# Gate rows summed and spread by TensorE, one whole reciprocal, and two modulation parts moved, in a two-block transformer kernel

**Profile.** The page is one execution under the profiler, slowest core; times in us unless marked ns, Lnnn a source line. Parts: engine busy times, 40 slices in busy tenths (PEclk is TensorE's granted clock), DMA queues, the critical chain, the costliest instruction groups (busy, mean ns, idle before and its releaser), DMA issues.

```text
span 1221.1 us, 20581 instructions
## 1 busy us (share of the span) xinstructions
PE 1154.0 (95%) x8864; PEld 930.8 (76%) x8864; DVE 606.3 (50%) x766; ACT 443.6 (36%) x530; POOL 52.8 (4%) x37
## 2 busy tenths in 40 slices
PE   6999999997989989999999999999798799999996
PEld 6999998997767749999999999888696544444443
DVE  5554456698544366545454662676585411111114
ACT  6343335642531136333334332665743211111112
POOL 0000000350032100000000000000000000000000
PEclk9999998998989999999999999999999699999999
DMA  9656565453655653656552442433155489999991
GB/s 344 206 181 197 174 198 163 139 171 105 241 215 176 238 189 131 198 173 199 177 189 88 138 148 95 138 104 104 38 171 208 173 330 423 423 421 422 422 422 57
DMA packets 119845, 254.30 MB, mean 208 GB/s; under 512 B 6097, under 2 KB 91361, under 8 KB 107234
## 3 DMA queue, kind: packets, MB, share of 16 engines
q1 hardware_dynamic: 116464, 248.53, 56.7%
q10 hardware_dynamic: 3314, 4.78, 1.1%
HBM read 252.24 MB, written 1.06 MB: 207 GB/s over the span
## 4 chain that ended last, share of the span: by engine, by line
PE 87%; DVE 8%; ACT 4%; issue 1%; DMA 0%; ACTq 0%; DVEq 0%
PE ps L637 51%; PE ps L618 33%; ACT arena L1282 2%; PE ps L625 1%; DVE ring_r L1765 1%; PE ps L1086 1%; DVE arena L2035 1%; DVE arena L1911 1%; ACT arena_r L1282 1%; ACT L1282 1%; DVE arena L1907 0%; DVE arena L1917 0%; DVE x L2196 0%; DVE arena L1914 0%; DMA cst<-in_consts 0%
## 5 line engine op out<-in xcount | busy, mean ns | idle before, releaser
L637 PE MATMUL ps<-hall_r,arena_r 128*128 128x256 f32 x1664 | 303.6, 283 | 2.7 <-DVE hall_r L1771 1.9
L1765 DVE TENSOR_TENSOR ring_r<-ring,arena_r 128x2048 fp32r<-128x2048 f32 x90 | 205.9, 2291 | 195.3 <-ACT arena_r L1282 193.1
L637 PE MATMUL ps<-arena_r 128*128 128x256 f32 (+1 forms) x1280 | 289.5, 321 | 6.0 <-DVE arena_r L2146 5.7
L637 PEld LDWEIGHTS ps<-hall_r,arena_r 128*128 128x128 f32 x1664 | 260.9, 191 | 5.1 <-issue 1.7
L637 PE MATMUL ps<-hall_r,ring_r 128*128 128x256 f32 x880 | 249.8, 284 | 0.0
L1282 ACT ACTIVATE arena_r<-ring 128x2048 fp32r<-128x2048 f32 x100 | 190.6, 1913 | 162.0 <-PE ps L637 152.5
L618 PE MATMUL ps<-arena 64*64 64x32 f32 (+10 forms) x2432 | 236.3, 309 | 3.7 <-issue 1.5
L637 PEld LDWEIGHTS ps<-arena_r 128*128 128x128 f32 x1280 | 211.8, 189 | 24.9 <-DVE arena_r L2146 6.1
L1282 ACT ACTIVATE arena<-ps 128x512 f32<-128x512 f32 (+4 forms) x146 | 85.7, 600 | 393.4 <-PE ps L637 210.2
L618 PEld LDWEIGHTS ps<-arena 128*64 128x64 f32 (+3 forms) x2432 | 148.1, 147 | 86.7 <-issue 75.5
L637 PEld LDWEIGHTS ps<-hall_r,ring_r 128*128 128x128 f32 x880 | 167.8, 191 | 0.9
(11 more groups left out here) (205 smaller groups left out, 933.4 us busy)
## 6 DMA issues: line engine op xcount, KB each, us to landing
ring<-in_w_in SPq DMA_DIRECT2D x35, 1024.0 KB, 5.1
ring<-in_w_exp_gate SPq DMA_DIRECT2D x32, 1024.0 KB, 11.9
arena<-in_w_exp_down SPq DMA_DIRECT2D x32, 1024.0 KB, 11.5
ring<-in_w_mod SPq DMA_DIRECT2D x24, 1024.0 KB, 5.6
ring<-in_ffn_gate SPq DMA_DIRECT2D x22, 1024.0 KB, 5.3
ring<-in_ffn_up SPq DMA_DIRECT2D x22, 1024.0 KB, 5.4
ring<-in_ffn_down SPq DMA_DIRECT2D x22, 1024.0 KB, 5.0
ring<-in_w_exp_up SPq DMA_DIRECT2D x16, 1024.0 KB, 14.4
```

The lines of the kernel that those rows point to most:

```text
L637: m = pe.matmul(out_, w[i], h[j], start=start and i + j == 0, stop=stop and j == 1, skip_group_check=group)
L1765: tt(lo(n), slot(n), hi(n), ALU.subtract).then_inc(S("w_lo"), 1)
```

**Starting point.**

- median of 3 runs: 1223.93 us (1223.85 to 1224.03)
- the profiled execution, its own time: 1223.93 us
- its span in the trace: 1221.1 us
- PE busy: 1154.0 us (95%)
- PE weight loads busy: 930.8 us (76%)
- VectorE busy: 606.3 us (50%)
- ScalarE busy: 443.6 us (36%)
- GpSimd busy: 52.8 us (4%)
- chain that ended last: PE 87%, VectorE 8%, ScalarE 4%
- mean granted clock of PE: 0.974

**Computes.**

```python
# first block
o_sb = stick_breaking_attention(q, k, v)
o_sb = rms_norm(o_sb, sb_out_norm.reshape(SB_HEADS, HEAD_DIM)).reshape(B, S, SB_WIDTH)
o_rw = rwkv7_time_mix(rw_in, ...)          # chunked recurrence, needs a 64x64 triangular inverse per head
x = x + jnp.concatenate([o_sb, o_rw], axis=-1) @ w_out
x = x + FFN_HALF * swiglu(rms_norm(x, norm_ffn2), ffn2_gate, ffn2_up, ffn2_down)
# second block
sh1, sc1, g1, sh2, sc2, g2 = split(silu(c) @ w_mod + b_mod, 6)
x_lat = x_lat + g1 * mix_l
...
x_lat = x_lat + g2 * hier_moe(h2_l, ...)
return rmsnorm(x_lat, final_g)
```

**Change tried.** It does four things:

- The modulation rows and the gates' bias rows are kept in `gb` instead of in the first half of `hall`.
- The gates' bias add on GpSimd and the way out to HBM and back are gone. Instead PE forms, for each quarter j, ones (one row of 128) times the gate row, plus ones times the bias row, into a PSUM bank: four matmuls of one row by 256 columns for each quarter, 16 in all (`gate_sums`). Quarters 0 and 1 stand before the output projection's third chunk, quarters 2 and 3 before its fourth. ScalarE copies the four banks into `gb`; the second FFN's matmuls wait for these copies.
- Of the w_mod parts 0 to 11, four instead of six come before the attention's first sums, and each of the four passes has two: one behind its sums, one at its end.
- The output norm's reciprocal is one operation of 128x1024 on VectorE with its four products behind it, all ahead of the inversion's first update. ScalarE waits for the four products before its first copy of level 1.

```diff
--- before.py
+++ after.py
@@ -358,7 +358,7 @@
 
 
 
-        mod_rows = hall[:, 0].rearrange("p k n -> p (k n)")
+        mod_rows = gb[:, :, :].rearrange("p g n -> p (g n)")
         gate_bias = mod_rows[:, 1536:2048].rearrange("p (g n) -> p g n", g=2)
         MOD_VECTORS = (0, 1, 3, 4)
 
@@ -449,8 +449,6 @@
 
             return ps[:, b0:b0 + 2, :].rearrange("p b (f n) -> p (b f) n", f=2)
 
-        gate_row = nc.dram_tensor("gate_row", (1, 2, D), F32, kind="Internal").ap()
-
         block = ctx.enter_context(nc.Block())
 
         w_four = a["w_four_out_2"].rearrange("(k p) n -> p k n", p=P)
@@ -591,13 +589,6 @@
             pool.wait_ge(*W("inv_x", 12))
             pool.memset(A(20, 2048), 0.0).then_inc(S("u_zero"), 1)
 
-            pool.wait_ge(*W("mod_kept", 3))
-            pool.wait_ge(*W("gate_bias", 64))
-            for j in range(4):
-                gates = mod_rows.rearrange("p (v n) -> p v n", n=256)[32 * j:32 * j + 1, 2:6:3, :]
-                pool.tensor_tensor(gates, gates, gate_bias[32 * j:32 * j + 1, :, :], ALU.add).then_inc(
-                    S("gates_biased"), 1)
-
             pool.wait_ge(*W("x4_done", 4))
             pool.memset(y_e, 0.0).then_inc(S("y_kept_v"), 1)
             pool.memset(pick_t, 0.0).then_inc(S("pick_t"), 1)
@@ -733,6 +724,18 @@
                             m = mm(ps[h * HD:(h + 1) * HD, 1, 16 * q + 4 * k:16 * q + 4 * k + 4], by_four[:, k, :],
                                    ident.rearrange("p (j r) -> p j r", j=4)[:, :, 0])
                 m.then_inc(S("mod_turned"), 1)
+
+            def gate_sums(j):
+
+                row = slice(32 * j, 32 * j + 1)
+                bank = (2, 3, 0, 1)[j]
+                for g in range(2):
+                    at_ = 256 * (2 + 3 * g)
+                    mm(ps[:, bank, g * 256:(g + 1) * 256], ones[row, :], mod_rows[row, at_:at_ + 256],
+                       start=True, stop=False, group=True)
+                    m = mm(ps[:, bank, g * 256:(g + 1) * 256], ones[row, :], gate_bias[row, g, :], start=False,
+                           group=True)
+                m.then_inc(S("gates_summed"), 1)
 
             pe.wait_ge(*W("ident_in", 16))
             norm_transposes("n1", 4)
@@ -884,18 +887,16 @@
 
             sb_scores(0)
             sb_scores(1)
-            for i in range(6):
+            for i in range(4):
                 mod_part(i)
             for p in range(4):
                 sb_sums(p)
-                mod_part((6, 7, 10, 11)[p])
+                mod_part(4 + 2 * p)
                 if p >= 1:
                     sb_values(p - 1)
                 if p + 2 < 4:
                     sb_scores(p + 2)
-                if p == 1:
-                    mod_part(8)
-                    mod_part(9)
+                mod_part(5 + 2 * p)
             sb_values(3)
             pe.wait_ge(*W("sbo_sq", 2))
             four(2, lambda o, k: mm(o, head_mean, sq[:, k, :]), "sbo_ms")
@@ -987,12 +988,18 @@
             four(2, lambda o, k: mm(o, head_mean, sq[:, k, :]), "y_var")
             out_rows(N_WOUT, 1)
             mod_turned()
+            pe.wait_ge(*W("y_root", 1))
+            pe.wait_ge(*W("gate_bias", 64))
+            gate_sums(0)
+            gate_sums(1)
             pe.wait_ge(*W("rw_out", 1))
             out_rows(N_WOUT, 2)
+            pe.wait_ge(*W("mod_cols", 3))
+            gate_sums(2)
+            gate_sums(3)
             out_rows(N_WOUT, 3)
             norm_transposes("n3", 4)
-            pe.wait_ge(*W("mod_cols", 3))
-            pe.wait_ge(*W("y_root", 1))
+            pe.wait_ge(*W("gates_kept", 4))
             ffn(N_FFN2, "f2")
 
             def product(j, group):
@@ -1514,6 +1521,7 @@
             f(kn, banks(2), ACT.Sqrt, bias=EPS_COL).then_inc(S("sbo_root"), 1)
 
 
+            act.wait_ge(*W("sb_out", 4))
             for level in range(1, 6):
                 for t in range(TT):
                     i = 2 * level + t
@@ -1543,12 +1551,10 @@
                 act.dma_start(ctx_x[:, t, :], a["ctx_2"][t * P:(t + 1) * P, :]).then_inc(S(f"ctx_in{t}"), 16)
             for n in range(HI_RING):
                 split(N_FFN2 + n)
-            act.wait_ge(*W("gates_biased", 4))
+            act.wait_ge(*W("gates_summed", 4))
             for j in range(4):
-                gates = mod_rows.rearrange("p (v n) -> p v n", n=256)[32 * j:32 * j + 1, 2:6:3, :]
-                act.dma_start(gate_row[:, :, 256 * j:256 * (j + 1)], gates).then_inc(S("gates_out"), 16)
-            act.wait_ge(*W("gates_out", 64))
-            act.dma_start(gb[:, :, :], gate_row[0].partition_broadcast(P)).then_inc(S("gates_kept"), 16)
+                f(gb[:, :, 256 * j:256 * (j + 1)], ps[:, (2, 3, 0, 1)[j], :].rearrange("p (g n) -> p g n", g=2),
+                  ACT.Copy).then_inc(S("gates_kept"), 1)
             norm("n3")
             norm_cols_hi("n3", lambda k: V("norm_ffn2", k))
 
@@ -1974,10 +1980,9 @@
                 sb_softplus(p + 1)
                 sb_exponent(p)
                 sb_exponent(p + 1)
-            def sb_out(k):
-
-                v.wait_ge(*W("sbo_root", 1))
-                link(v.reciprocal(kn[:, k, :], kn[:, k, :]))
+            v.wait_ge(*W("sbo_root", 1))
+            link(v.reciprocal(kn, kn))
+            for k in range(4):
                 stt(mix[0][:, k, :], banks(4)[:, k, :], V("sb_out_norm", k), kn[:, k, :], ALU.mult,
                     ALU.mult).then_inc(S("sb_out"), 1)
 
@@ -2000,8 +2005,6 @@
                     cols = blocks_of_8(inv_tt[:, s8, :], level, 1)
                     tt(cols, cols, ps[:, 3, 0:256].rearrange("p (i b n) -> p i b n", i=8, n=2 ** level),
                        ALU.add).then_inc(S("tt_added"), 1)
-                if level < 5:
-                    sb_out(level - 1)
 
             for c in range(NCH):
                 rows_ = slice((c % 2) * CH, (c % 2 + 1) * CH)
@@ -2041,7 +2044,6 @@
                 split(N_FFN2 + n)
             add_rows("x2_done", N_WOUT + 4, 1.0)
             norm_rows("n3")
-            v.wait_ge(*W("gates_out", 64))
             norm_cols_lo("n3", lambda k: V("norm_ffn2", k))
             for t in range(TT):
                 v.wait_ge(*W("ctx_root", t + 1))
@@ -2183,8 +2185,6 @@
                 tt(y_mix_lo[:, s2, :], y_mix[:, s2, :], y_mix_hi[:, s2, :], ALU.subtract).then_inc(
                     S("y_mix_lo"), 1)
 
-            v.wait_ge(*W("gates_kept", 16))
-
             def add_gated(tag, gate, b0, used=None):
 
                 for t in range(TT):
```

**Predicted.** PE was taken to set the pace, with short waits for VectorE or ScalarE. Edits of 3.0, 8.1 and 6.3 us made 17.4; clock added 3.6 and returned 0.8: 20.2 us, so 1244 us, range 1239 to 1248, slower 0.96.

**After the run.** Run time went up by 1.7%.

| | before | after |
|---|---|---|
| median of 4 runs | 1223.89 us (1223.38 to 1224.03) | 1243.67 us (1242.12 to 1244.72) |
| ratio after to before, 95% interval | | 1.0174 (1.0150 to 1.0198) |
| the profiled execution, its own time | 1223.93 us | 1241.8 us |
| its span in the trace | 1221.1 us | 1240.0 us |

The account below looks back on a forecast made before the run.

Parts of the forecast that it names:

- Each edit puts work on PE's chain, and what goes was off it: Whole change: all three edits lengthen PE's chain, 17.4 us before clock effects; the gate row's HBM trip saves nothing.
- The opposite case: Behind attention and inversion, weight loads set the pace and absorb the delays: about 1222 us; given little, faster 0.02.
- The reciprocal makes PE wait 8.1 us: Inversion's start: VectorE's first update waits for the 6.55 us reciprocal and four products, about 1.8 us; PE's slack 0.3 us.
- The clock after that wait costs 2.4 us: Inversion: after an idle stretch of some 8 us, PE runs at half clock, costing 2.4 us.
- Three w_mod parts of 1.0 us ahead of links of the chain, 3.0 us: Attention: one more part ahead of the second sums, the fourth sums and the last values, 3.0 us together.
- at even odds 2.4 us of half clock at the first sums: Attention: 4.6 us idle before the first sums may bring half clock, as much as 2.4 us at even odds.
- A one-row matmul is no cheaper, 7.3 us for the sixteen: Gate sums before the output chunks: 32 records of 256 columns take 7.3 us, 6.3 us after PE's idle time absorbs part.
- Filling PE's idle 1.06 us keeps the clock up and returns 0.8 us: Output projection: filling the gap before the third chunk may keep the clock up in the last chunks, returning 0.8 us.

**Why the prediction was right, and which of its terms were not.**

The change was predicted to cost 20.2 us, 1244 us in all, and cost 19.8 us, 1243.67 us. The main cause is a VectorE reciprocal of 128x1024, 6.55 us long, that was put on the chain ahead of the matrix inversion: with four quarter reciprocals put back into the inversion's levels, and all else as changed, the kernel took 1234.48 us, so this edit costs 9.2 us, and from the end of the square root ahead of it to the end of the recurrence that kernel's trace takes 64.6 us against 73.8, again 9.2 us. The gate vectors' one-row matmuls cost 7.1 us by the medians (alone in the kernel before: 1230.97 against 1223.89 us) and 6.5 us by the traces. The moved w_mod parts (pieces of the product with w_mod, 16 records each) are left with 3.5 us (1234.48 less 1230.97). Those two times are not clear of noise from each other, but the traces have 3.8 us: the attention takes 35.2 us with the parts moved and 31.4 us with them put back, as in the kernel before.

Point by point:

- **Each edit puts work on PE's chain, and what goes was off it: right.** From the attention's first softplus product to the adding of the output projection to x the changed kernel's trace takes 19.5 us more, and the second FFN's longest piece has the same 186.19 us in both traces, starting 19.53 us later. The opposite case, that stages paced by weight loads take up the delay, did not come about; 0.6 us comes back further on. With only the gate edit and half of its matmuls left out the kernel took 1225.66 us, although all of the new waits and copies were in it. Its output projection grew by 1.2 us in the trace, which is two groups of matmuls of 1.1 us each, less the idle 1.06 us before the third chunk, so the waits and copies cost next to nothing.
- **The reciprocal makes PE wait 8.1 us: right.** The trace has 8.16 us of idle time, released by VectorE, and the timeline shows why it is not won back: VectorE now idles 3.54 us in a level where it had idled 1.35 with a quarter reciprocal in it. Quarters of 1.75 us had fitted under PE's work.
- **The clock after that wait costs 2.4 us: too high.** It cost 1.0 us. The figure was read from a stretch of 4.06 us of idle time; after 8.16 us the granted clock was down already before PE resumed and was at 1.00 again some 3 us later. That is one trace: in the kernel with the parts put back, the same 8.16 us of idle time were followed by a loss of 2.0 us in the same 256 matmul records (9.9 us, start to start, against 7.9 at full clock).
- **Three w_mod parts of 1.0 us ahead of links of the chain, 3.0 us, and at even odds 2.4 us of half clock at the first sums: 4.2 us predicted, 3.8 in the trace.** The attention's first sums took 3.24 us instead of 2.02 after 4.53 us of idle time, and with the parts put back 2.02 again. But the premise, that the length of the idle time decides, does not hold: with only the gate edit in, they took 3.50 us after 2.81 us of idle time, against 2.02 after 2.80 in the kernel before. The times cannot price this edit: the kernel with the parts put back took 1239.0, 1239.3, 1252.8 and 1252.8 us.
- **A one-row matmul is no cheaper, 7.3 us for the sixteen: wrong.** At full clock sixteen records (two quarters) took 2.89 us, start to start, instead of 3.66, and all four quarters in a row 4.84 us. The premise itself holds: inside a quarter records of 256 columns start 0.22 us apart, and the kernel before starts its records of 512 columns on one row 0.43 us apart (32 records at 0.22 us come to 6.9 us, a little under the 7.3). What the term left out is overlap. Its rows were of matmuls that all use partition 0; here the quarters use partitions 0, 32, 64 and 96 and a PSUM bank each, and in the trace the next quarter's records begin 0.97 us after a quarter's first, so that four records overlap where two did. The Trainium skill, TensorE: Matmul & The Clock Gate, Part 3 (Packing small matmuls), says that small matmuls placed in different groups of 32 partitions run concurrently in the array. By that the trace agrees as to neighbouring quarters; inside a quarter the matmuls share their partitions.
- **Filling PE's idle 1.06 us keeps the clock up and returns 0.8 us: wrong, with the sign reversed.** The clock fell all the same, to a mean of 0.64 over the first two quarters. The first two quarters took 4.49 us instead of 2.89, 1.6 us lost, and the output projection's third chunk behind them was as slow as before (8.8 us instead of 7.0). With all sixteen matmuls ahead of the fourth chunk the third and the fourth both took 8.83 us. The loss is not a fixed one: the same code, with the quarter reciprocals or with the parts put back, took 3.3 and 1.7 us more for the output projection. In the traces that have 42.0 us for it, this edit's 6.5 us in the trace are 5.8 us of matmuls at full clock, less 1.06 us of idle time used, plus about 1.7 us of clock.

The time was met partly by luck: the large terms, the reciprocal's wait and the parts, were about right, and the errors of the others had different signs: too much for the clock after the reciprocal (1.4 us), for the one-row matmuls (1.5 us) and for the attention (0.4 us), too little for the clock around the one-row matmuls (2.5 us).

What stays open: which single event sends the clock to half. With the reciprocal cut to a quarter, PE's idle stretch fell to 3.36 us, yet the 256 records after it ran at half clock nearly throughout, 13.41 us against 8.92, and the kernel took 1243.87 us, no less than the change. And why two runs of the kernel with the parts put back took 13.6 us more than the other two no trace shows.

**What to carry to other kernels.**

Before a long operation on one engine is put ahead of a stage, read on that engine what its pieces cost where they stand: idle time left behind each piece says that they are free there, and merging them puts their whole length on the chain. Price small matmuls by rows of the same shape in the same partitions, since in these traces neighbours in other groups of 32 partitions overlapped. And give an idle stretch of PE a range rather than a price: its wait can be read to 0.1 us, the clock after it cannot. For the same reason compare stages between marks of a trace, not only times, when an edit is worth a few microseconds: here the same stage differed by up to 7.9 us without an edit in it.

**What the hardware showed that was not expected.**

- The same 192 records of the inversion, reached after the same kind of short wait for nothing (1.5 to 1.8 us of "issue"), took 5.8 us in the traces of before and after, and 10.51 us at a granted clock of 0.50 in two others whose edit lies much later. The stage of inversion and recurrence then took 72.6 us instead of 64.7. These 8 us, which no edit explains, are more than the cost of any of the edits but the reciprocal's. The Trainium skill, TensorE: Matmul & The Clock Gate, Part 1 (What's actually happening), says that what the gate goes by runs free of the kernel, so that the same kernel can start with slow stretches of different length from run to run; these traces show such a difference in the midst of a kernel, as the stage took 64.7 us in the gate-edit kernel without its bias matmuls, whose code up to there is that of the two slow ones.
- A shorter wait of PE was followed by a longer stretch at half clock: 3.36 us of idle time by about 13.5 us at 0.54, 8.16 us by about 3 us at 0.50 to 0.60, and in a second trace by a loss twice as large (2.0 us against 1.0). So few traces show a spread, not a rule.
- Two quarters of one-row matmuls took 1.1 us as eight records, without the bias, and 2.9 us as sixteen. In both, a quarter's records start 0.22 us apart. Without the bias the two quarters start within 0.02 us of each other and overlap wholly; with it the second starts 0.97 us after the first, with the first's fifth record, and only half of each overlaps.
